# Attention maxima in two parts with two rows a head, turned with their sign, and the values' scale applied in the division

## The edit

The 65 maxima of a head are cut in two parts: 33 (the prompt and the first 1024 queries) and 32 (the other 1024 queries). The first part and four of the second are computed in steps 16 to 32 of the head before, the other 28 in steps 0 to 14 of the head itself. Each part has a row of its own: part 0 is turned at step 30 of the head before, part 1 at step 15 of its own head, and the scores wait for it at step 17. The maxima are turned as they are, and the scaling after it negates them. Before the loop, 37 maxima instead of 65 stand among the projection tiles. A group of outputs is divided in two VectorE operations: reciprocal, and a product with both the scale and the reciprocal. A tile of the first layer is only renamed.

```diff
     PEAKS = [("pp", 0, 0)] + [("s", t, c) for t in range(NT_S) for c in range(SEQ_S // CH)]
     NPK = len(PEAKS)
+    CUT = 1 + NPK // 2
+    PART_ENDS = [CUT, NPK]
+    TILES_OF_PART = [[*range(8), NT_S, NT_S + 1], list(range(8, NT_S))]
+    spread = lambda steps: [(step, point) for step, n in steps for point in ((), (1,), (1, 3), (0, 1, 2))[n]]
+    AHEAD_POINTS = spread([(step, 0 if step == 19 else 2 + (step % 2 == 0 and step != 16 or step == 29)) for step in range(16, 30)])
+    EARLY_POINTS = spread([(31, 2), (32, 2)])
+    LATE_POINTS = spread([(0, 2), (1, 2)] + [(step, 3 if step in (6, 10) else 2) for step in range(4, 15)])
+    AHEAD = len(AHEAD_POINTS) + len(EARLY_POINTS)
+
+    PEAK_AT = {at: (1, i) for i, at in enumerate(AHEAD_POINTS + EARLY_POINTS)}
+    PEAK_AT.update({at: (0, AHEAD + i) for i, at in enumerate(LATE_POINTS)})
+
+    ROW_AT = {(AHEAD_POINTS[-1][0] + 1, 1): (1, 0), (LATE_POINTS[-1][0] + 1, 1): (0, 1)}
+    assert len(AHEAD_POINTS) == CUT and AHEAD + len(LATE_POINTS) == NPK
     PEAK_TILE = {}
-    for i in range(NPK):
-        PEAK_TILE.setdefault(12 + i * 44 // NPK, []).append(i)
-    ROW_TILE = 57
-    PEAK_POINTS = [(step, point) for step in range(6, NU) for point in ((0, 1, 2) if step % 2 == 0 else (1, 3) if step < 22 else (1, 2, 3))]
-    PEAK_POINTS = PEAK_POINTS[:NPK]
-    PEAK_AT = {at: i for i, at in enumerate(PEAK_POINTS)}
-    ROW_STEP = PEAK_POINTS[-1][0] + 1
+    for i in range(AHEAD):
+        PEAK_TILE.setdefault(13 + i * 40 // AHEAD, []).append(i)
+    ROW_TILE = 48
+
+    def placed(table, H, step, point):
+
+        dH, which = table.get((step, point), (HEADS, 0))
+        return (H + dH, which) if H + dH < HEADS else None
...
-            def rows(H):
+            def rows(H, part):
                 s = H % 2
-                sp.wait_ge(rows_read, H + 1)
-                sp.dma_start(q2[s][ROW:ROW + 1, 0, 0:SEQ_S], peak_rows[0:NT_S]).then_inc(row_in[s], 16)
-                sp.dma_start(q2[s][ROW:ROW + 1, 0, SEQ_S:TOK], peak_rows[NT_S:NT]).then_inc(row_in[s], 16)
+                sp.wait_ge(rows_read[part], H + 1)
+                if part == 0:
+                    sp.dma_start(q2[s][ROW:ROW + 1, 0, SEQ_S:TOK], peak_rows[0][8:10]).then_inc(row_in[0][s], 16)
+                    sp.dma_start(q2[s][ROW:ROW + 1, 0, 0:QW], peak_rows[0][0:8]).then_inc(row_in[0][s], 16)
+                else:
+                    sp.dma_start(q2[s][ROW:ROW + 1, 0, QW:SEQ_S], peak_rows[1][:]).then_inc(row_in[1][s], 16)
...
                 store(H, 0)
                 if H == HEADS - 1:
                     sp.dma_start(m.w_out_raw[:], a["mla_w_out"]).then_inc(m.ahead_in, 16)
+                rows(H, 1)
                 store(H, 1)
                 if H + 1 < HEADS:
-                    rows(H + 1)
+                    rows(H + 1, 0)
...
                 kind, t, c = PEAKS[i]
-                s, dst = H % 2, aux[i % 2]
+                n = H * NPK + i
+                s, dst = H % 2, aux[n % 2]
                 if i == 0 and H:
                     pe.wait_ge(kq_in, 48 * H)
-                    pe.wait_ge(evacuated, (H - 1) * NG + 1)
-                if i >= 2:
-                    pe.wait_ge(peak_done, H * NPK + i - 1)
+                if n >= 2:
+                    pe.wait_ge(peak_done, n - 1)
+                if i == 1 and H:
+                    pe.wait_ge(rows_read[1], H)
+                if i == CUT + 1:
+                    pe.wait_ge(rows_read[0], H + 1)
+                if i == AHEAD + 4:
+                    pe.wait_ge(evacuated, H * NG + 1)
+                if H == 0 and i == 0:
+                    pe.wait_ge(first_k_in, 16)
+                    pe.wait_ge(k_rope, 2)
+                    pe.wait_ge(first_q_in[0], 32)
+                elif H == 0 and i % 16 == 1:
+                    x = i // 16 + 1
+                    pe.wait_ge(first_q_in[x % 2], 32 * (x // 2 + 1))
...
-            def peak_row(H):
-
-                pe.wait_ge(neg_done, H * 2 + 2)
-                nc.tensor.transpose(aux[1][0:NT, 0:P], negpeak[:], m.ident[:]).then_inc(row_mm, 1)
+            def peak_row(H, part):
+
+                bank = aux[(H * NPK + PART_ENDS[part] - 1) % 2]
+                pe.wait_ge(top_done, H * 2 + 1 + part)
+                nc.tensor.transpose(bank[0:len(TILES_OF_PART[part]), 0:P], top[part][:], m.ident[:]).then_inc(row_mm, 1)
...
                     if n == 0:
-                        pe.wait_ge(row_in[s], H // 2 * 32 + 32)
+                        wait_row(pe, H, 0)
+                    if n == 1 + NKT:
+                        wait_row(pe, H, 1)
...
                         pe.wait_ge(v_in[s], 16 * (H // 2 + 1))
+                        pe.wait_ge(peak_done, H * NPK + AHEAD + 4)
...
-                src = aux[i % 2]
+                src = aux[(H * NPK + i) % 2]
                 dve.wait_ge(peak_mm, H * NPK + i + 1)
                 if kind == "pp":
-                    nc.vector.reduce_max(peaks[:, 4 * NT_S:4 * NT_S + 2], src[:].rearrange("p (t k) -> p t k", t=2), AX.X)\
+                    nc.vector.reduce_max(top[0][:, 8:10], src[:].rearrange("p (t k) -> p t k", t=2), AX.X)\
                       .then_inc(peak_done, 1)
                 else:
                     nc.vector.reduce_max(peaks[:, 4 * t + c:4 * t + c + 1], src[:], AX.X).then_inc(peak_done, 1)
-
-            def peak_row(H):
-                dve.wait_ge(peak_done, (H + 1) * NPK)
-                nc.vector.tensor_reduce(negpeak[:, 0:NT_S], peaks[:, 0:4 * NT_S].rearrange("p (t c) -> p t c", c=4),
-                                        AX.X, ALU.max, negate=True).then_inc(neg_done, 1)
-                nc.vector.tensor_scalar(negpeak[:, NT_S:NT], peaks[:, 4 * NT_S:4 * NT_S + 2], -1.0, None, ALU.mult)\
-                  .then_inc(neg_done, 1)
-                dve.wait_ge(row_mm, H + 1)
+                if i + 1 in PART_ENDS:
+                    top_of(H, PART_ENDS.index(i + 1))
+
+            def top_of(H, part):
+                dve.wait_ge(peak_done, H * NPK + PART_ENDS[part])
+                nc.vector.reduce_max(top[part][:, 0:8], peaks[:, part * 32:part * 32 + 32].rearrange("p (t c) -> p t c", c=4), AX.X)\
+                  .then_inc(top_done, 1)
+
+            def peak_row(H, part):
+                src = aux[(H * NPK + PART_ENDS[part] - 1) % 2]
+                dve.wait_ge(row_mm, 2 * H + part + 1)
                 if H:
-                    dve.wait_ge(row_in[(H - 1) % 2], (H - 1) // 2 * 32 + 32)
-                nc.vector.tensor_scalar(peak_rows[:], aux[1][0:NT, 0:P], P_LOG, 1.0 / K_ROW, ALU.add, ALU.mult).then_inc(rows_read, 1)
+                    wait_row(dve, H - 1, part)
+                nc.vector.tensor_scalar(peak_rows[part][:], src[0:len(TILES_OF_PART[part]), 0:P], -1.0 / K_ROW, P_LOG / K_ROW, ALU.mult, ALU.add)\
+                  .then_inc(rows_read[part], 1)
 
             def lower(u):
                 n = u % NU
@@ -2150,11 +2191,10 @@
                 nc.vector.reciprocal(by, src[:, :, HD]).then_inc(recips, 1)
                 if i >= 2:
                     dve.wait_ge(m.mixed.stored[i % 2], m.mixed.stored_until(i - 2))
-                dve.wait_ge(recips, 2 * i + 1)
-                nc.vector.tensor_scalar(by, by, m.scales[:, V_UNDO:V_UNDO + 1], None, ALU.mult).then_inc(recips, 1)
-                dve.wait_ge(recips, 2 * i + 2)
-                nc.vector.tensor_tensor(into, src[:, :, 0:HD], by.rearrange("p (t o) -> p t o", o=1).to_broadcast([P, n, HD]),
-                                        ALU.mult).then_inc(evacuated, 1)
+                dve.wait_ge(recips, i + 1)
+                nc.vector.scalar_tensor_tensor(into, src[:, :, 0:HD], m.scales[:, V_UNDO:V_UNDO + 1],
+                                               by.rearrange("p (t o) -> p t o", o=1).to_broadcast([P, n, HD]),
+                                               ALU.mult, ALU.mult).then_inc(evacuated, 1)
...
-                    if H + 1 < HEADS:
-                        for point in range(4):
-                            if (step, point) in PEAK_AT:
-                                peak(H + 1, PEAK_AT[step, point])
-                        if step == ROW_STEP:
-                            peak_row(H + 1)
+                    for point in range(4):
+                        at = placed(PEAK_AT, H, step, point)
+                        if at:
+                            peak(*at)
+                        row = placed(ROW_AT, H, step, point)
+                        if row:
+                            peak_row(*row)
```

More of the change, by code:

```diff
@@ L748, in local_stage @@
         biased, probs, probsT = sb("biased", [P, 3, W]), sb("probs", [P, TL + 1, W]), sb("probsT", [P, 2, 3 * P])
-        negpeak, total, rtotal = sb("negpeak", [P, U]), sb("total", [P, U]), sb("rtotal", [P, U])
+        top, total, rtotal = sb("top", [P, U]), sb("total", [P, U]), sb("rtotal", [P, U])
         score_ps = [ps(f"score{i}", [P, CH]) for i in range(SB)]
@@ L931, in _ @@
                     nc.scalar.activation(probs[:, i % (TL + 1), cols], biased[:, i % 3, cols], ACT.Exp,
```

(35 more changed lines are left out.)

## The computation

```python
q_nope, q_pe = q[..., :MLA_NOPE], q[..., MLA_NOPE:]
k_nope, v = kv[..., :MLA_NOPE], kv[..., MLA_NOPE:]
...
s = (jnp.einsum('bqhd,bkhd->bhqk', qn_b, k_nope)
     + jnp.einsum('bqhd,bkd->bhqk', qp_b, k_pe)).astype(jnp.float32)
p = jax.nn.softmax(s, axis=-1).astype(v.dtype)
return jnp.einsum('bhqk,bkhd->bqhd', p, v)
```

## The kernel as it stood

| What | Value |
| --- | --- |
| time, median of 3 runs | 3630.85 us (3629.64 to 3631.29) |
| the profiled execution's own time / its span | 3635.98 / 3634.0 us |
| TensorE, VectorE, ScalarE, GpSimd busy, share of the span | 93%, 61%, 54%, 20% |
| 1024 maxima of 512 columns on VectorE | 662.1 us, mean 685 ns |
| exponentials, rounded and full | 533.4 and 530.8 us, mean 1010 and 1005 ns |
| differences on VectorE / GpSimd | mean 1264 / 2131 ns |

### Its profile

How to read it: one execution, slowest core, us unless ns; L and a number is a source line. 1 busy time by engine, 2 the same in 40 slices (tenths; PEclk the granted TensorE clock), 3 DMA queues, 4 the chain that set the end, 5 groups by cost and what they waited for, 6 DMA issues and landing times. The chain is left out here.

```text
span 3634.0 us, 66478 instructions
## 1 busy us (share of the span) xinstructions
PE 3391.5 (93%) x27254; PEld 2470.3 (68%) x27254; DVE 2220.1 (61%) x4068; ACT 1975.2 (54%) x3157; POOL 738.9 (20%) x439
## 2 busy tenths in 40 slices
PE   6999999979999899789986899999999999999899
PEld 3778888877888678668764555555555555555687
DVE  5444443237877655564435577777777777776444
ACT  5333333336776522344444677777777777777521
POOL 0000000011000000000025544444444444444200
PEclk8999999989999999899998999999999999999999
DMA  5453231237756244113346211111111222111243
GB/s 222 159 116 127 76 110 64 72 87 140 150 111 132 82 148 139 63 49 125 114 130 165 70 37 38 39 39 38 38 37 38 50 44 52 37 38 55 82 139 105
DMA packets 342549, 322.90 MB, mean 89 GB/s; under 512 B 212519, under 2 KB 292399, under 8 KB 334791
## 3 DMA queue, kind: packets, MB, share of 16 engines
q1 hardware_dynamic: 328256, 308.15, 30.8%
q10 hardware_dynamic: 13991, 10.52, 1.5%
HBM read 207.04 MB, written 118.18 MB: 89 GB/s over the span
## 5 line engine op out<-in xcount | busy, mean ns | idle before, releaser
L1927 PE MATMUL ml_scores<-ml_q,ml_k 97*128 97x512 f16 (+1 forms) x3168 | 794.8, 376 | 17.8 <-DMA ml_q<-ml_peak_rows 17.8
L2073 ACT ACTIVATE ml_p_hi<-ml_scores 128x1024 f16<-128x1024 f32 (+1 forms) x528 | 533.4, 1010 | 337.7 <-PE ml_scores L1927 318.5
L1904 POOL TENSOR_TENSOR ml_p_lo<-ml_p_f,ml_p_hi 128x1024 f16<-128x1024 f32 x256 | 545.5, 2131 | 756.4 <-ACT ml_p_f L2074 756.4
L2124 DVE TENSOR_REDUCE ml_peaks<-ml_aux 128x1 f32<-128x512 f32 x1024 | 662.1, 685 | 59.7 <-PE ml_aux L1927 50.1
L2074 ACT ACTIVATE ml_p_f<-ml_scores 128x1024 f32<-128x1024 f32 (+1 forms) x528 | 530.8, 1005 | 0.0
L2142 DVE TENSOR_TENSOR ml_p_lo<-ml_p_f,ml_p_hi 128x1024 f16<-128x1024 f32 (+1 forms) x272 | 343.8, 1264 | 232.0 <-ACT ml_p_f L2074 231.4
L1927 PEld LDWEIGHTS ml_scores<-ml_q,ml_k 97*128 97x128 f16 x3168 | 286.5, 98 | 282.7 <-DMA ml_q<-ml_peak_rows 11.5
L1927 PE MATMUL ml_aux<-ml_k,ml_q 96*128 96x512 f16 (+1 forms) x1056 | 397.3, 381 | 51.7 <-DVE ml_peaks L2124 44.7
L677 DVE TENSOR_TENSOR pr_x_lo<-hT,pr_x_hi 128x512 fp32r<-128x512 f32 (+1 forms) x280 | 178.4, 638 | 355.8 <-ACT pr_x_hi L664 355.0
L2006 PE MATMUL ml_out_ps<-ml_v,ml_p_hi 128*128 128x65 f16 x4096 | 382.7, 193 | 2.4 <-DVE ml_mixed L2156 1.0
L2007 PE MATMUL ml_out_ps<-ml_v,ml_p_hi 128*128 128x64 f16 x4096 | 380.0, 191 | 0.0
(11 more groups left out here) (265 smaller groups left out, 6010.8 us busy)
## 6 DMA issues: line engine op xcount, KB each, us to landing
late_w<-in_ada_w SPq DMA_DIRECT2D x32, 512.0 KB, 3.9
pr_w_raw<-in_ev_w SPq DMA_DIRECT2D x6, 2048.0 KB, 8.4
o_raw<-mixT SPq DMA_DIRECT2D x18, 512.0 KB, 4.6
x<-o_x SPq DMA_DIRECT2D x18, 512.0 KB, 3.1
gate_rows<-gt_result SPq DMA_DIRECT2D x36, 256.0 KB, 2.6
v<-gt_heads SPq DMA_DIRECT2D x36, 256.0 KB, 2.0
ml_k<-k SPq DMA_DIRECT2D x16, 576.0 KB, 5.5
ml_v<-v SPq DMA_DIRECT2D x16, 576.0 KB, 5.4
```

Of the source, the lines that this page charges most:

```text
L1904: nc.gpsimd.tensor_tensor(p_lo[:, u % 3, 0:w], p_f[:, u % 2, 0:w], p_hi[:, u % 3, 0:w], ALU.subtract).then_inc(lo_pool, 1)
L1927: return nc.tensor.matmul(dst, lhsT, rhs, start=start, stop=stop)
L2073: nc.scalar.activation(p_hi[:, u % 3, 0:w], src[:, 0:w], ACT.Exp).then_inc(exp_done, 1)
L2124: nc.vector.reduce_max(peaks[:, 4 * t + c:4 * t + c + 1], src[:], AX.X).then_inc(peak_done, 1)
```

## Forecast, written ahead of the run

TensorE was taken to set the pace of the attention loop. 45 us less over 15 heads, 7 us less for the first row and 4 us more in the last head made 48 us: 3582 us, range 3563 to 3603.

## Measured

Run time went down by 1.7%.

The changed kernel takes 3570.93 us (median of 4 runs, 3569.13 to 3572.79) for 3631.07 us before: the ratio is 0.9833, with a 95% interval of 0.9821 to 0.9845, or 60 us less. The profiled execution has a span of 3570.9 us for 3634.0.

What follows compares the result with a forecast made beforehand.

Steps and rivals of the forecast that it cites:

- the rounding of a head's gain from 2.85 to 3 us: Attention loop: with the negation and scaling removed from VectorE, a head's gain was put at 3 us.
- TensorE sets the pace: Attention loop: TensorE is busy 82.15 us of a head's about 85 us, ScalarE only 63.11 us.
- Fewer crowded pairs save 1.5 us a head, because VectorE has no slack in them: Two-step pairs with six maxima: the sixth costs 0.66 us; one such pair of four stays, saving 1.5 us a head.
- The wait for the negated maxima goes, 0.7 us a head: Loop: TensorE's 11.1 us wait in 15 heads should go, as turns now stand a step behind their reduction.
- The wait for the row goes, 0.65 us a head: TensorE's 17.8 us wait for rows, 8.0 before the first head, should go; rows have about two steps to land.
- 3 us a head, 45 us: Heads of the attention loop: each takes 3 us less, 45 us over 15 heads.
- The first row comes earlier, 7 us: Before the first head: the first row comes nine tiles earlier, 7 us less.
- The last head gets 28 maxima, 4 us more: Last head: it gets 28 maxima that it did not have, 4 us more.
- The way to the other side, a second row that lands late: Each head's second row lands late: 4 us lost in each of 16 heads, about 3645 us; slower had chance 0.04.

## Afterwards

### Why the prediction was right, and where its reasons were not

The time, 3570.9 us, lies in the forecast range (3563 to 3603), 11 us below the forecast of 3582. That the forecast came so near is in good part luck. It looked for 45 us in the first 15 heads of the loop, and 40.7 were measured there, but they hang on a part of the change to which it gave almost no price (with the old division put back these heads took 1282.1 us, for 1273.3 before the change and 1232.6 after it); and the stretch before the loop gave 14 us more than forecast.

- **The main cause was not in the sum.** It is that the new division does without the small scaling inside SBUF, which GpSimd holds up, and dearly so once the maxima stand in their new places. The prediction put the operations taken off VectorE into the rounding of a head's gain from 2.85 to 3 us and looked for the rest in the places of the maxima. The two belong together. The new places with the old three-operation division took 3621.5 us, 9 us less than the kernel before (3630.5). The new division in the old places took 3629.4 us, no difference beyond the interval. Both together took 3570.9 us: about 50 of the 60 us appear only when both are there.

  The old middle operation, which scales 8 or 2 reciprocals a partition from SBUF to SBUF, takes 0.23 us when GpSimd is idle and up to 2.05 us when it isn't, and every long one ended within 0.04 us of the end of a GpSimd operation. With maxima ahead of it in its order, VectorE comes to the scaling of step 2 just after GpSimd has begun a difference of 2.13 us; then the two engines hold each other up in turn (VectorE's next difference takes 3.00 us for 1.23, GpSimd's next product 1.44 for 0.46), and the step from unit 3 to unit 4 takes 5.34 us for 2.28. 3.06 us in each of 15 heads are 46 us, and TensorE's waits for VectorE's product and difference come to 48.1 us in that kernel's loop. A third operation that reads PSUM instead took 0.22 us each time and left the time at 3571.2 us, so it is not the number of operations. That the maxima of steps 31, 32, 0 and 1 are what brings VectorE there late is read from the timelines; no run moved those alone.

  The Trainium skill, SBUF — State Buffer, section "Who interferes with whom", says that VectorE and GpSimd share one pair of SBUF ports as an exclusive lock, that a tensor_scalar in a two-port mode takes it, and that an instruction with at most one SBUF input outside these modes doesn't. The traces agree: 1.17 to 2.05 us beside GpSimd for the scaling inside SBUF, 750 to 752 ns in all 32 of the new product of 512 columns, which reads its outputs from PSUM; 16 of them ran beside an operation of GpSimd. That the ports are the reason is the page's; the traces show the waiting and its end.

- **"TensorE sets the pace"** held over a whole head, of which it is busy 81.12 of 82.29 us, but not in every step. In one mid-loop head of the kernel before, it was idle for 1.7 us of the nine steps from unit 30 to unit 6 of the next head, which had one maximum, waiting for the turn, the row and the differences.

- **"Fewer crowded pairs save 1.5 us a head, because VectorE has no slack in them"** was wrong in cause and too large. TensorE's waits for the reductions in the loop hardly changed (15.6 us before, 14.7 after, in 15 heads): four long steps a head became two. VectorE had idle time in the crowded pairs. What is dear is a third maximum in a step in which VectorE also makes a difference: two banks are full and the reduction that would free one stands behind the difference. With three maxima a step in eleven steps a pair took 6.17 us for 5.15, and the kernel 3626.8 us.

- **"The wait for the negated maxima goes, 0.7 us a head"** was right in size, and the reason was not. It was said that the turn now stands a step behind the reduction; it stood so before as well. VectorE came to the negation only behind the difference of unit 30. Moving the negation ahead of that, in the kernel before and with one row a head, took 11.7 us off the time (3619.6 us).

- **"The wait for the row goes, 0.65 us a head"**: it went, but taking it away by itself is worth nothing that can be told. With the row sent a step earlier in the kernel before, TensorE no longer waited for it, and waited 13.4 us instead of 4.6 for GpSimd's differences; the time was 3618.5 us for the 3619.6 of the negation moved alone. The gain in those steps comes from putting maxima into them: before, the nine steps after units 30 to 32 and 0 to 5 had one maximum and took 20.1 us, of which 0.7 us is the wait for the turn; after, they have thirteen maxima and take 20.6 us, with TensorE idle for 0.1 us of them in one mid-loop head.

- **"3 us a head, 45 us"** came to 2.7 us and 40.7 us, by the mix of reasons above. Without the new division a head took 85.2 us, more than the 84.8 before (medians of heads 2 to 13).

- **"The first row comes earlier, 7 us"** was mis-sized and named the smaller part. The stretch from the first projection product to the first exponential shrank by 21.4 us. With all 65 maxima put back among the projection tiles it grew by 16.6 us; with only the row late, by 4.1 us.

- **"The last head gets 28 maxima, 4 us more"** was right: it took 4.0 us more.

- **The way to the other side, a second row that lands late**, did not come about: in the loop TensorE waits for no row.

What stays open: the first layer, which the change doesn't touch, was 4.2 us shorter in the profile after than in that before; it varied by 7 us between profiles, so a few us of the 60 may lie there. No run was made with the port conflict itself changed (GpSimd's differences moved), only with the operation that meets it.

### What to carry to other kernels

Before filling an engine's idle steps, look at the spread of durations of its small operations, not at their mean: an operation of 0.23 us that sometimes takes 1.5, as in the kernel before, tells of a wait that costs nothing only while there is room beside it. Two parts of a change that do nothing or little alone can be worth the whole together, so each should be tried with and without the other. When a wait is taken away, name what the engine waits for next; if the step is paced elsewhere, only more work in it, not fewer waits, pays.

### What was not expected of the hardware

A VectorE operation of 8 or 2 values on each of 128 partitions inside SBUF took 0.23 us beside an idle GpSimd and up to 2.05 us beside a busy one, ending with GpSimd's operation to within 0.04 us in all 32 long cases of the changed kernel with the old division and all 17 of the kernel before. The difference of 1024 values a partition, with both inputs in SBUF, also took longer beside GpSimd: 1.23 us alone and 3.00 us behind a GpSimd operation that had begun 0.20 us earlier. The profile shows such a wait as busy time of the engine that waits. The reductions out of PSUM kept a mean of 685 ns in both kernels.
